# Attention in a hybrid diffusion step: row sums divided out in the transposition of the probabilities

### What is the reference?

```python
p = jax.nn.softmax(jnp.concatenate([l_loc, l_ctx, sk], axis=-1), axis=-1).astype(v.dtype)   # group C: no sk
return (jnp.einsum('bkgqs,bksd->bkgqd', p[..., :span], vi)
        + jnp.einsum('bkgqp,bkpd->bkgqd', p[..., span:-1], cv))
```

### What does the change do?

The reciprocal of each unit's row sums is taken on GpSimd (a power of -1 on one column), which then scales the identity matrix by it, row by row. The blocks of probabilities are multiplied by this diagonal matrix instead of being transposed by the identity, so that they leave TensorE transposed and divided. The transposition becomes a plain float32 matmul. The reciprocal and its broadcast on VectorE, the rows on TensorE and the copy of the row on ScalarE are gone, and the multiplication on VectorE becomes a copy. The transposition of a unit now waits for its diagonal.

```diff
--- before.py
+++ after.py
@@ -98,7 +98,7 @@
         mod = sb("mod", [P, 48, 2])
         s1 = sb("s1", [P, 2, KT, 2])
         cols = sb("cols", [P, 32])
-        att = sb("att", [P, 16])
+        att = sb("att", [P, 20])
         rt = sb("rt", [P, KT, NE])
         tri = sb("tri", [P, NE, NE], BF16)
         before = sb("before", [P, P], BF16)
@@ -172,7 +172,7 @@
             spread_ready spread_free_v spread_free_a conv_sq conv_sum conv_r ssq_out rstd_ready
             prod_ready prod_free_v prod_free_a hn_sq hn_sum hn_r w_high h_high h_low proj_done
             conv_ready conv_exp gate_exp rope_ready rope_out sc_ready lg_ready p_ready pt_ready
-            pt_copied pv_ready lg_read r_ready rb_ready o_free mixer_a_done mixer_d_done rpb_loaded out_ready out_free f_ready
+            pt_copied pv_ready lg_read inv_ready o_free mixer_a_done mixer_d_done rpb_loaded out_ready out_free f_ready
             f_free f_exp hid_ready out_stored states_out new_kv cache_in attn_done gdn_cols gdn_cols_in gdn_cols_ex gdn_mm gdn_el gdn_cp front_ln rope_free decay_scanned gla_exp gla_front gla_pf
             gla_masked gla_copied gla_pm gla_state""".split()
         S = {n: sem(n) for n in names}
@@ -1564,11 +1564,8 @@
         def ptbuf(u):
             return scr[:, (u % 4) * 768:(u % 4) * 768 + 768]
 
-        def att_rec(i):
-            return scr[:, 3072 + P * (i % 2):3072 + P * (i % 2) + P].rearrange("p (u c) -> p u c", u=2)
-
-        def att_row(i):
-            return scr[:, 3328 + P * (i % 2):3328 + P * (i % 2) + P]
+        def inv_diag(u):
+            return scr[:, 3072 + P * (u % 4):3072 + P * (u % 4) + P]
 
         def pv_bank(i):
             return bank(6 + i % 2)
@@ -1593,8 +1590,10 @@
             pe.wait_ge(S["p_ready"], l * NU + u + 1)
             if u:
                 pe.wait_ge(S["pt_copied"], l * NU + u)
+            pe.wait_ge(S["inv_ready"], l * NU + u + 1)
             for j in range(PAIRS[u // 2]["n"] // P):
-                mm = nc.tensor.transpose(ps[:, 4 * 512 + j * P:4 * 512 + (j + 1) * P], lbuf(u)[:, j * P:(j + 1) * P], ident[:, :])
+                mm = nc.tensor.matmul(ps[:, 4 * 512 + j * P:4 * 512 + (j + 1) * P], lbuf(u)[:, j * P:(j + 1) * P], inv_diag(u),
+                                      start=True, stop=True)
             mm.then_inc(S["pt_ready"], 1)
 
         def pv_pe(pe, l, i):
@@ -1609,11 +1608,8 @@
                 for p, h in enumerate(HALVES):
                     vc = x["vc"][p]
                     v = vtok[:, x["loc"][j], vc:vc + L] if j < len(x["loc"]) else cv[:, j - len(x["loc"]), vc:vc + L]
-                    nc.tensor.matmul(pv_bank(i)[h, 0:P], v, ptbuf(2 * i + p)[:, j * P:(j + 1) * P],
-                                     start=(j == 0), stop=(j == n - 1))
-            pe.wait_ge(S["r_ready"], l * NPR + i + 1)
-            for p, h in enumerate(HALVES):
-                mm = nc.tensor.matmul(pv_bank(i)[h, 256:256 + P], att_rec(i)[:, p, :], ident[:, :], start=True, stop=True)
+                    mm = nc.tensor.matmul(pv_bank(i)[h, 0:P], v, ptbuf(2 * i + p)[:, j * P:(j + 1) * P],
+                                          start=(j == 0), stop=(j == n - 1))
             mm.then_inc(S["pv_ready"], 1)
 
         def attn_pe(pe, l):
@@ -1675,19 +1671,24 @@
                     logits_dve(dve, l, i)
                 if i in (1, 3):
                     side_end_dve(dve, l, i // 2)
-                if 1 <= i <= NPR:
-                    if i >= 3:
-                        dve.wait_ge(S["pv_ready"], l * NPR + i - 2)
-                    dve.wait_ge(S["p_ready"], l * NU + 2 * i)
-                    a = 8 + 2 * ((i - 1) % 2)
-                    nc.vector.reciprocal(att_rec(i - 1),
-                                         att[:, a:a + 2].unsqueeze(2).to_broadcast([P, 2, L])).then_inc(S["r_ready"], 1)
                 if i >= 3:
                     x = PAIRS[i - 3]
-                    dve.wait_ge(S["rb_ready"], l * NPR + i - 2)
-                    nc.vector.tensor_tensor(hT[:, x["o"], x["t"] * P:(x["t"] + 1) * P], pv_bank(i - 3)[:, 0:P],
-                                            att_row(i - 3), ALU.mult).then_inc(S["o_free"], 1)
+                    dve.wait_ge(S["pv_ready"], l * NPR + i - 2)
+                    nc.vector.tensor_copy(hT[:, x["o"], x["t"] * P:(x["t"] + 1) * P], pv_bank(i - 3)[:, 0:P]).then_inc(S["o_free"], 1)
             meet("dve", dve)
+
+        def attn_pool(pool, l):
+
+            nc.gpsimd.memset(att[:, 16:17], -1.0)
+            pool.drain()
+            for u in range(NU):
+                pool.wait_ge(S["p_ready"], l * NU + u + 1)
+                if u >= 4:
+                    pool.wait_ge(S["pt_ready"], l * NU + u - 3)
+                z = 8 + 2 * (u // 2 % 2) + u % 2
+                nc.gpsimd.tensor_tensor(att[:, 12 + u % 4:13 + u % 4], att[:, z:z + 1], att[:, 16:17], ALU.pow)
+                pool.drain()
+                nc.gpsimd.tensor_scalar(inv_diag(u), ident[:, :], att[:, 12 + u % 4:13 + u % 4], None, ALU.mult).then_inc(S["inv_ready"], 1)
 
         def attn_act(act, l):
             hn_act(act, l, 1)
@@ -1699,7 +1700,7 @@
                     z = 8 + 2 * (u // 2 % 2) + u % 2
                     act.wait_ge(S["lg_ready"], l * NPR + u // 2 + 1)
                     if u >= 4:
-                        act.wait_ge(S["r_ready"], l * NPR + u // 2 - 1)
+                        act.wait_ge(S["inv_ready"], l * NU + u - 3)
                     nc.scalar.activation(lbuf(u)[:, 0:n], lbuf(u)[:, 0:n], ACT.Exp, bias=att[:, a:a + 1],
                                          accum_out=att[:, z:z + 1]).then_inc(S["p_ready"], 1)
 
@@ -1716,11 +1717,6 @@
                 copy(2 * i - 1)
                 exp(2 * i + 1)
                 copy(2 * i)
-                if i >= 2:
-                    act.wait_ge(S["pv_ready"], l * NPR + i - 1)
-                    if i >= 4:
-                        act.wait_ge(S["o_free"], l * NPR + i - 3)
-                    nc.scalar.copy(att_row(i - 2), pv_bank(i - 2)[:, 256:256 + P]).then_inc(S["rb_ready"], 1)
             act.drain().then_inc(S["attn_done"], 1)
             meet("act", act)
 
@@ -2431,6 +2427,7 @@
                 pool.dma_start(A["new_v"][l], vtok[:, 0, :]).then_inc(S["states_out"], 16)
                 pool.wait_ge(S["mixer_d_done"], l + 1)
                 pool.dma_start(A["new_std"][l], st_d[0][:]).then_inc(S["states_out"], 16)
+                attn_pool(pool, l)
                 if l == 0:
                     pool.wait_ge(S["hk_ready"], 2 * KT)
                     for g in range(N_GROUP):
```

### What does the profiler show before the change?

One profiled execution on the slowest core, in us unless ns is written; L12 is line 12 of the kernel. 1 busy time (PEld: TensorE's weight loads), 2 busy tenths in 40 slices (PEclk: granted clock), 3 DMA queues, 4 the chain that ended last, 5 costly groups with the idle time before them and its releaser, 6 DMA issues.

```text
span 2341.7 us, 52233 instructions
## 1 busy us (share of the span) xinstructions
PE 2140.9 (91%) x22734; PEld 1344.6 (57%) x22734; DVE 1605.5 (69%) x2611; ACT 1120.6 (48%) x1500; POOL 84.2 (4%) x94
## 2 busy tenths in 40 slices
PE   4999999897899999998999999898789999998994
PEld 2566689665455555554566699564644444444441
DVE  3746567775554544538646577894489999988796
ACT  3332544454432222214333444473278888877673
POOL 0000000000000000000000000000011110100001
PEclk8999999998999999999999999898689999999997
DMA  8211010351143453211220010100199999999895
GB/s 325 82 56 38 1 49 4 147 217 52 65 184 133 177 202 144 91 55 38 80 66 28 1 49 4 76 2 1 67 400 405 404 405 416 405 379 361 308 392 205
DMA packets 58293, 381.25 MB, mean 163 GB/s; under 512 B 7281, under 2 KB 8433, under 8 KB 16593
## 3 DMA queue, kind: packets, MB, share of 16 engines
q1 hardware_dynamic: 46704, 321.01, 34.9%
q0 software_dynamic: 11360, 56.89, 6.3%
HBM read 362.41 MB, written 15.47 MB: 161 GB/s over the span
## 4 chain that ended last, share of the span: by engine, by line
PE 80%; DVE 11%; ACT 4%; DMA 2%; DVEq 2%; issue 1%; ACTq 0%; SPq 0%; POOL 0%; PEldq 0%
PE ps L147 12%; PE ps L148 11%; PE ps L149 11%; PE ps L2077 8%; PE ps L2051 5%; PE ps L2052 5%; PE ps L2053 5%; PE ps L1279 2%; PE ps L324 2%; PE ps L1293 2%; PE ps L1289 2%; DMA ring<-in_wmod 1%; DVE att L1665 1%; DVE work L261 1%; PE ps L1597 1%
## 5 line engine op out<-in xcount | busy, mean ns | idle before, releaser
L147 PE MATMUL ps<-scan,work 128*128 128x512 f16 (+1 forms) x1024 | 286.9, 304 | 31.6 <-DVE work L261 21.1
L148 PE MATMUL ps<-scan,work 128*128 128x512 f16 (+1 forms) x1024 | 289.0, 303 | 0.0
L149 PE MATMUL ps<-scan,work 128*128 128x512 f16 (+1 forms) x1024 | 284.1, 303 | 0.0
L2035 DVE SCALAR_TENSOR_TENSOR work<-ring,work 128x2048 f16<-128x2048 f32 x68 | 154.2, 2288 | 21.3 <-ACT work L2031 21.3
L1758 DVE SCALAR_TENSOR_TENSOR xT<-ps,mod,xT 128x128 f32<-128x128 f32 x208 | 102.1, 544 | 93.4 <-PE ps L149 93.3
L2035 DVE SCALAR_TENSOR_TENSOR scan<-ring,scan 128x2048 f16<-128x2048 f32 x68 | 155.5, 2288 | 8.3 <-ACT scan L2031 8.3
L147 PEld LDWEIGHTS ps<-scan,work 128*128 128x128 f16 x1024 | 101.2, 99 | 99.6 <-issue 40.1
L147 PE MATMUL ps<-pj,scan 128*128 128x128 f16 (+1 forms) x544 | 150.7, 301 | 7.4 <-DVE pj L505 5.0
L2035 DVE SCALAR_TENSOR_TENSOR pj<-hT,pj 128x2048 f16<-128x2048 f32 x68 | 152.6, 2284 | 6.3 <-ACT pj L2031 6.3
L148 PE MATMUL ps<-pj,scan 128*128 128x128 f16 (+1 forms) x544 | 154.0, 301 | 0.0
L261 DVE SCALAR_TENSOR_TENSOR work<-ring,work 128x2048 f16<-128x2048 f32 x52 | 118.4, 2287 | 48.5 <-ACT work L254 48.0
(11 more groups left out here) (431 smaller groups left out, 5038.8 us busy)
## 6 DMA issues: line engine op xcount, KB each, us to landing
ring<-in_e SPq DMA_DIRECT2D x136, 1024.0 KB, 8.6
hT<-in_e SPq DMA_DIRECT2D x68, 1024.0 KB, 8.0
ring<-in_d SPq DMA_DIRECT2D x33, 1024.0 KB, 6.2
ring<-in_win SPq DMA_DIRECT2D x24, 1024.0 KB, 4.9
ring<-in_wmod SPq DMA_DIRECT2D x20, 1024.0 KB, 9.2
pj<-in_wmod POOLq DMA_DIRECT2D x12, 1024.0 KB, 7.7
hT<-in_wmod POOLq DMA_DIRECT2D x12, 1024.0 KB, 15.8
yslots<-pj POOLq DMA_DIRECT2D x17, 512.0 KB, 8.7
```

What stands on the lines that cost most here:

```text
L147: nc.tensor.matmul(out, w[0], x[0], start=start, stop=False)
L148: nc.tensor.matmul(out, w[0], x[1], start=False, stop=False)
L149: return nc.tensor.matmul(out, w[1], x[0], start=False, stop=stop)
L2035: nc.vector.scalar_tensor_tensor(msplit(n)[1], mring(n), W_SCALE, msplit(n)[0], ALU.mult, ALU.subtract).then_inc(S["m_used"], 1)
```

### What were the times without the change?

| | |
|---|---|
| median of 3 runs | 2344.34 us (2344.14 to 2346.19) |
| profiled execution | 2343.45 us, span 2341.7 us |
| busy share of the span | PE 91%, DVE 69%, ACT 48%, GpSimd 4% |
| attention of layer 0, about | 444 to 551 us of the span |
| attention of layer 1, about | 1491 to 1585 us of the span |
| DVE reciprocal, L1683 | 40 times, median 953 ns |
| ACT copy of the row, L1723 | 40 times, median 272 ns |
| DVE multiplication, L1688 | 40 times, median 228 ns |

### What was expected?

The prediction took TensorE and VectorE, both nearly full in the attention, as the limits. Second passes of 37.6 us less 10 for rows, 8 for idle time and 1 for ends gave +18.6: 2363 us, 8 in 10 between 2350 and 2379.

### What happened to the run time?

The edit cost 1.5% of the run time.

With the change the kernel takes 2382.94 us (median of 4 runs, 2380.88 to 2383.94) against 2345.27 us before on the same chip: ratio 1.0154, 95% interval 1.0133 to 1.0174, 37.7 us slower. The profiled execution took 2380.88 us and has a span of 2379.1 us, 37.4 us more than before.

The account below looks back on a forecast made before the run.

Parts of the forecast that it names:

- GpSimd's part: GpSimd's power and product in the attentions, estimated at 1 to 1.5 us a unit, taken as hidden behind the values' products.
- the second pass on TensorE: In both attentions, 352 blocks as plain float32 products need a second pass each: 37.6 us more on TensorE.
- 8 us taken up by idle time: TensorE's idle time in the two attentions, mostly waits for VectorE and copies, was expected to give 8 us back.
- The price of 0.107 us: Cost of each block's second pass on TensorE, from six transpositions following each other in 0.64 us.
- The removals: In the attention, about 1.0 us of a pair leaves VectorE, a 0.27 us copy ScalarE, and the rows TensorE.
- 10 us for the rows on TensorE: TensorE loses the rows in the attentions, 4 instructions in about 0.25 us a pair: 10 us less.
- 1 us at the ends: Shorter ends of the two stages, with no row, copy and product behind the last values: 1 us less.
- the second pass would vanish behind weight loads and gaps: TensorE's second pass hides, VectorE the only limit, about 0.7 us saved on each of 32 large pairs: 2322 us; faster 0.09.
- GpSimd would set the pace: Above 2.5 us a unit GpSimd would set the attention's pace, the range's upper end; no separate chance given.

### Why was the prediction off?

The forecast was slower by 18.6 us, 2363 us, between 2350 and 2379; the kernel got slower by 37.7 us. The direction and the main mechanism were right. One step failed: GpSimd's part was put at nothing, and it cost 14.7 us. The lengths given below are those of the two attentions together, 214.1 us before the change and 249.0 us after it.

**Main cause: the second pass on TensorE.** That a plain float32 product of a block takes two instructions where the transposition takes one was read from the counts (352 transpositions for 352 blocks, 160 instructions for the 80 products of the rows), and is what the trace shows: 704. Put alone into the kernel before, the second pass made its two attentions 28.6 us longer and the kernel 2377.96 us against 2347.9 us. Within the changed kernel, with TensorE's wait for GpSimd taken away, it cost 30.2 us, and that is most of the loss of 37.7 us. The prediction had 37.6 us for it less 8 us taken up by idle time, 29.6 us net. The net figure is right, and in part by luck, for both of its terms were low: TensorE's busy time grew by 40.8 us (38.6 us in the kernel before), and 10.6 us of idle time (10.0 us) took it up. The price of 0.107 us was that of a transposition, while instructions of the plain product follow each other at 1.42 / 12 = 0.118 us. And the idle time outside the wait for weights was read as some 10 us in the two attentions before the change, where the profile has 28.1 us (29.9 less 1.8 for the weights).

**The removals.** The reciprocal and its broadcast on VectorE, the products and the copy of the row and the lighter last step were put at 10 us for the rows on TensorE and 1 us at the ends. With all of them gone, but with the blocks transposed in one instruction by the plain identity and without TensorE's wait for GpSimd, the attentions took 204.1 us against 214.1 us before: 10.0 us. About right too. TensorE's busy time fell by 11.0 us in it and its idle time rose by 1.0 us, so VectorE's 31 us of lost work bought nothing beyond that. TensorE was full as well: in the middle of layer 1's attention it was busy for 19.0 and 19.5 us of 20 before and for 19.5 and 19.3 us in that kernel. In the changed kernel VectorE is busy for only 12.7 to 13.0 us of 20 there.

**The step that failed: "I take them as hidden", said of GpSimd's power and diagonal.** The prediction gave it no term in the sum. The estimate of 1 to 1.5 us a unit was good for most units (0.57 + 0.17 + 0.61 = 1.35 us), but the first unit of each layer took 2.7 and 2.2 us. The rows that the prediction had are from the middle of the attention, where a unit of 768 keys has the other unit's blocks and the values' products between its exponential and its own blocks, and there it does hide: TensorE is busy 20.00 of 20 us. It does not hide at the start, where four pairs have 128 keys only and the products between are short. With TensorE's wait taken away and the blocks multiplied by the plain identity, all else as in the changed kernel, the attentions took 234.3 us in place of 249.0 us and the kernel 2366.72 us in place of 2382.94 us. So the wait costs 14.7 us: 11.3 us of TensorE idle, half of it from the first gap of each layer, which goes from 2.96 to 5.8 us, and 3.4 us of longer busy time, with the granted clock at 0.92 and 0.93 of full speed where it was 0.95. Some 6 us of the 7 that each layer loses are lost by the third unit of 512 keys, in about the first quarter of the attention. With the power left out, and so 0.74 us less to wait for each diagonal, 9.8 of these 14.7 us came back, all of them idle time. The heavier TensorE did take up some 10 us of the old idle time, and the waits for the diagonals put as much in its place.

The sum of the measured parts is -10.0 for the removals, +30.2 for the second pass, +14.7 for the diagonal's wait behind it: 34.9 us in the attentions, against -10.0 - 1 + 29.6 = 18.6 us in the prediction, which had none of the last. The terms are taken in this order; with one instruction a block the same wait cost 19.5 us by the profiles and 16.9 us by the medians. The other 2.5 us of the span lie outside the attentions, where the spans of kernels that differ only inside them vary by more than that; no cause is claimed for them.

**The rivals.** That the second pass would vanish behind weight loads and gaps, with 2322 us, did not happen: the weight path was slower itself, 12 loads in 1.42 us where 6 took 0.64 us, and the second pass alone cost 28.6 us. That GpSimd would set the pace, at over 2.5 us a unit, did not happen either; it is free for over half of the time in the middle.

### What carries over to other kernels?

Folding a scale into a transposition changes the kind of instruction: count what a block costs as a plain float32 product before moving anything off another engine, and look at which engine is full. A producer put between two engines on a hand-over has to be judged where the pipeline is emptiest, at the start and at small tiles, not where the work is long enough to cover it; 1.35 us a unit that were free in the middle cost 14.7 us over two attentions, most of it near their starts. Where two engines are both near full, taking work from one of them alone gives little (VectorE lost about a fifth of its work in the attentions, to no gain of its own), and an addition to the other costs most of its length: 40.8 us more of TensorE's busy time made the attentions 30.2 us longer.

### What did the runs show of the hardware?

A plain float32 block of 128x128 takes more than twice the weight path of a transposed one: 1.42 us for 12 loads against 0.64 us for 6, with a median of 192 against 140 ns a load. The matmuls of six blocks took 1.60 us against 0.85 us, 1.9 times. The Trainium skill, page "TensorE: Matmul & The Clock Gate", section "Terms", calls the transpose mode "4× faster for FP32" on trn2, without saying than what. The measured factor here, against a plain float32 product by the identity, is 1.9 for the matmuls and 2.2 for the loads, and that is what this account goes by.

In this kernel GpSimd's instructions are stretched while VectorE runs an operation that reads two tensors from SBUF. The timeline of the changed kernel at the start of layer 0's attention (start us, us):

```profile
447.01 1.49 DVE L1110 TENSOR_TENSOR hT<-hT,pj 128x1280 f32<-128x1280 f32 x1
447.06 1.88 POOL L1689 TENSOR_TENSOR att<-att 128x1 f32<-128x1 f32 x1 [8.18 <-ACT work L1704]
449.13 0.62 POOL L1691 TENSOR_SCALAR scan<-ident,att 128x128 f32<-128x128 f32 x1 [0.19 <-issue]
449.72 0.58 POOL L1689 TENSOR_TENSOR att<-att 128x1 f32<-128x1 f32 x1
```

The power takes 1.88 us in place of 0.57 and ends 0.44 us after VectorE's addition (447.01 + 1.49 = 448.50); in layer 1 it takes 1.43 us and ends 0.43 us after the same addition. That is a part of the first gap of 5.8 us in each layer. It is not only that these are GpSimd's first instructions of the stage: in the two attentions seven of its 160 instructions took 0.89 us or more, two of them the first, and all seven ran beside one of the two such operations of VectorE (L1107 and L1110); a later diagonal of layer 1, at 1521.80 us, took 1.75 us. A diagonal that lay wholly inside L1648, which reads one tensor from SBUF and one from PSUM, took its usual 0.61 us (1563.40 us, inside 1563.18 to 1564.40):

```profile
1563.18 1.22 DVE L1648 SCALAR_TENSOR_TENSOR work<-ps,pj 128x1024 f32<-128x1024 f32 x1 [1.47 <-PE ps L1595]
1563.40 0.61 POOL L1691 TENSOR_SCALAR scan<-ident,att 128x128 f32<-128x128 f32 x1 [0.17 <-issue]
```

The Trainium skill, page "SBUF — State Buffer", section "SBUF: two separate sides", has this as an exclusive lock on a port pair that an operation of VectorE with two SBUF inputs and a GpSimd operation that reads SBUF take in turn; the trace agrees, with GpSimd's ends 0.4 to 0.5 us after VectorE's. No run here moved VectorE's addition away, so what it costs the kernel was not measured.
